# Output weights on VectorE alone, U of all quarters loaded at once, states made in one block, weight loads moved ahead of the turns of states

## The diff under test

VectorE makes all of W2; GpSimd keeps the low halves and the memsets. U has four buffers (the two new ones lie where the powers were, and later TO), so TO is cleared only after all states are made. CTT moves to another place. TensorE makes the states of the four quarters in one block behind `responses`, with two products of quarter 1 put ahead of them. VectorE's order changes: U evictions earlier, `conv_h(0)` and `conv_b(0)` inside the weight work, fewer scan steps ahead of `conv_b(1)`. At the start the C transposes, `squares`, the sine and the vectors change places. SP issues groups 15 and 16 ahead of `states_turn(0)` and `states_turn(1)`.

```diff
-M_RS = (1, 2, 5)
-M_CT, M_CB, M_S0 = 3, 6, 7
+M_CT = 1
+M_RS = (3, 4, 5)
+M_CB, M_S0 = 6, 7
...
-        UU = [at(f"U{b}", [P, CH, UW], D0 + 18560 + 4 * CH * UW * b) for b in range(2)]
+        UU = [at(f"U{b}", [P, CH, UW], (D0 + 18560, C0 + 16384)[b // 2] + 4 * CH * UW * (b % 2)) for b in range(4)]
... SP
+            conv_group(G_P2)
             conv_group(G_P2 + 1)
             sp.wait_ge(s_uz, 1)
-            sp.wait_ge(s_us[0], 32)
-            load_u(0)
+            for q in (0, 1):
+                sp.wait_ge(s_us[q], 32)
+                load_u(q, UU[q])
             conv_group(G_P2 + 2)
...
+            sp.wait_ge(s_uz, 2)
             for q in (2, 3):
                 sp.wait_ge(s_us[q], 32)
-                sp.wait_ge(s_md, M_IN(q - 2) + 4)
-                load_u(q)
+                load_u(q, UU[q])
+                conv_group(G_P2 + 1 + q)
             conv_group(G_P2 + 5)
-
+            sp.wait_ge(s_w2, 1)
+            sp.dma_start(w2scr, W2[:, :, :, HG:HG + P]).then_inc(s_w2s, 16)
+            conv_group(G_P2 + 6)
+            conv_group(G_P2 + 7)
+
+            sp.wait_ge(s_mf, M_G + 4)
             sp.wait_ge(s_z, 1)
...
-            for g in range(G_P2 + 7, G_P2 + 11):
+            for g in range(G_P2 + 8, G_P2 + 12):
                 conv_group(g)
             states_turn(0)
-            conv_group(G_P2 + 11)
-            states_turn(1)
...
                 if isinstance(i, int):
-                    states_turn(2 + j)
+                    states_turn((1, 3)[j])
                 sp.wait_ge(s_wl, i * 4 + (G_P3 + 2 * j))
                 load(1, tiles_of(woa, m), CT)
                 if isinstance(i, int):
+                    if j == 0:
+                        states_turn(2)
... GpSimd
-            power_rows(nc.gpsimd, own.link, W2, CTT, range(NJ // 2), CH + 1, MTP, -1,
-                       (lambda: None, lambda: lo(4, 0))).then_inc(s_w2, 1)
-            pool.wait_ge(s_mf, M_W1)
+            pool.wait_ge(s_xl1, NCH * DT)
+            pool.wait_ge(s_xsp, 16)
+            clear_u(0)
+            lo(4, 0)
+            lo(5, 1)
+            pool.wait_ge(s_mf, M_AP + 2)
+            clear_u(1)
+            for g in range(6, 10):
+                lo(g, g % 2)
+            pool.wait_ge(s_md, M_IN(CT))
             nc.gpsimd.memset(TO[:, :, :], 0.0).then_inc(s_z, 1)
... ScalarE
-            conv_hi(0, 1)
+            conv_hi(0, 2)
             tap(0)
-            conv_hi(0, 2)
...
+            conv_hi(1, 0)
+            conv_hi(1, 1)
+            va_hi(0)
+            for k in range(4):
+                evict_misc(M_G + k, GB[:, 4 * k:4 * k + 4, :],
+                           bank(M_G + k)[0:2 * HG, :].rearrange("p (j n) -> p j n", n=P))
             act.wait_ge(s_w2s, 16)
-            evict_states(0)
-            evict_states(1)
-            va_hi(0)
-            conv_hi(1, 0)
-            evict_states(2)
-            evict_states(3)
-            conv_hi(1, 1)
+            for q in range(CT):
+                evict_states(q)
... VectorE
-            conv_h(0)
+            power_rows(nc.vector, link, W1T, BB, range(NJ), CH, MT, 1, (lambda: None, lambda: conv_h(0))).then_inc(s_w1t, 1)
             conv_c(0)
-            conv_b(0)
+            power_rows(nc.vector, link, W2, CTT, range(NJ), CH + 1, MT, -1, (lambda: None, lambda: conv_b(0))).then_inc(s_w2, 1)
... TensorE
-            conv_product(0, 2)
+            conv_product(1, 0)
+            conv_product(1, 1)
             responses()
-            inputs_to_states(0)
-            inputs_to_states(1)
-            conv_product(1, 0)
-            inputs_to_states(2)
-            inputs_to_states(3)
-            conv_product(1, 1)
+            for q in range(CT):
+                inputs_to_states(q)
             conv_product(1, 2)
```

More of the change, by code:

```diff
@@ L754, in _ @@
             hi(1, 1, None)
+            squares(0)
             for t in range(3, 6):
@@ L757, in _ @@
             split_x(1)
-            squares(0)
+            squares(1)
             for t in range(6, 9):
@@ L779, in _ @@
                 last.then_inc(s_mf, 1)
-            rs_evict(2)
+            roots(0)
+            roots(1)
+            squares(2)
+            roots(2)
+            hi(2, 0, N_U + 1)
+            for c in range(3):
+                rs_evict(c)
             hi(3, 1, N_U + 2)
@@ L783, in _, with powers, conv_hi @@
             evict_misc(M_S0, S0[:, :, :, :], bank(M_S0)[:, 0:256].rearrange("p (c j b) -> p c j b", c=2, b=NB))
+            act.wait_ge(s_ang, 1)
+            copy(CS[:, :, :], KF[:, :, :], ACT.Sin).then_inc(s_sin, 1)
             store_u(0)
             store_u(1)
+            def powers(k):
+                r0, r1 = ((0, NPOW1), (NPOW1, NPOW))[k]
+                evict_misc(M_AP + k, APT[:, r0:r1, :], bank(M_AP + k)[:, 0:(r1 - r0) * NJ].rearrange("p (r j) -> p r j", j=NJ))
+            def conv_hi(q, part):
+                g = 3 * q + part
+                hi(G_P2 + g + 2, g % 2, N_P2 + g + 1)
             hi(4, 0, N_U + 3)
@@ L1115, in evict_u @@
                 last.then_inc(s_ev, 1)
+            evict_u(0)
+            evict_u(1)
             dve.wait_ge(s_sin, 1)
@@ L1177, in _ @@
             cmul(r(5, 0), r(1, 0), r(4, 0), 4)
+            evict_u(2)
             for k in range(3):
@@ L1180, in _ @@
             nc.vector.tensor_copy(Q1[:, 0, 0:1], AP[:, NPOW - 1, 0:1]).then_inc(s_pow, 1)
-            evict_u(2)
+            evict_u(3)
             dve.wait_ge(s_mf, M_AP + 1)
@@ L1192, in _ @@
             link(tt(BB[:, 1], BB[:, 1], mt, ALU.add))
[L1194 to L1202, removed]
             blk = S[:, :, :, 2 * NB:SW].rearrange("p j c (i b) -> p c j i b", i=CH)
@@ L1310, in va_lo @@
                 tt(tile(VA, VA_HI[q] + 1), TA[:, :], tile(VA, VA_HI[q]).bitcast(F32), ALU.subtract).then_inc(s_vl, 1)
-            conv_h(0)
+            power_rows(nc.vector, link, W1T, BB, range(NJ), CH, MT, 1, (lambda: None, lambda: conv_h(0))).then_inc(s_w1t, 1)
             conv_c(0)
-            conv_b(0)
+            power_rows(nc.vector, link, W2, CTT, range(NJ), CH + 1, MT, -1, (lambda: None, lambda: conv_b(0))).then_inc(s_w2, 1)
+            dve.wait_ge(s_md, M_G)
+            link(nc.vector.memset(BBP[:, :, :, :], 0.0))
+            for two in range(2):
+                rows = slice(two * NS, two * NS + NS)
+                last = nc.vector.tensor_copy(BBP[rows, :, :, two * HG:(two + 1) * HG], BB[rows, :, :, :])
+            last.then_inc(s_bbp, 1)
             va_lo(0)
             conv_h(1)
+            conv_c(1)
             dve.wait_ge(s_mf, M_IN(CT))
             nc.vector.memset(S[:, :, :, 0:1], 0.0)
-            scan_steps(1, 3)
-            conv_c(1)
-            scan_steps(3, 5)
+            scan_steps(1, 4)
             conv_b(1)
             va_lo(1)
-            scan_steps(5, 7)
+            scan_steps(4, 6)
             conv_h(2)
-            scan_steps(7, CH)
-            scan_levels(0, 2)
+            scan_steps(6, CH)
+            scan_levels(0, 1)
             conv_c(2)
-            scan_levels(2, 4)
+            scan_levels(1, 4)
             scan_samples()
@@ L1546, in x_turn @@
                         pe.wait_ge(s_xe[half], t)
-                    if t == 2 and half == 0:
+                    if t == 3 and half == 0:
                         pe.wait_ge(s_mf, M_VEC + 1)
@@ L1591, in _ @@
             pe.wait_ge(s_idn, 5)
-            x_turn(0)
-            x_turn(1)
+            for t in range(3):
+                x_turn(t)
             pe.wait_ge(s_vec, 16 * 8)
-            pe.wait_ge(s_xe[0], 2)
+            pe.wait_ge(s_xe[0], 3)
             b = misc(M_VEC)
@@ L1618, in _ @@
                 last.then_inc(s_md, 1)
+            u_chunk(1, 1, False)
+            u_chunk(0, 2, True)
+            rs_turn(0)
+            rs_turn(1)
             u_chunk(1, 2, False)
@@ L1645, in _ @@
             powers(0)
+            group(G_P2)
+            product(N_P2, N_P2, 0, DT, XH, XL)
             powers(1)
-            for part in range(2):
+            for part in (1, 2):
                 group(G_P2 + part)
-                product(N_P2 + part, N_P2 + part, part * D, DT, XH, XL)
+                product(N_P2 + part, N_P2 + part, (part % 2) * D, DT, XH, XL)
             pe.wait_ge(s_w1t, 1)
-            for s in range(8):
-                b = misc(M_W1 + s)
+            for k in range(8):
+                b = misc(M_W1 + k)
                 for j in range(4):
-                    c, jj = divmod(4 * s + j, NJ)
+                    c, jj = divmod(4 * k + j, NJ)
                     last = tr(b[:, j * P:(j + 1) * P], W1T[:, c, jj, :], IDN[:, :])
```

96 lines of the change are left out of this document (30 added, 66 removed).

## The computation

```
xn = RMSNorm(x);  [h | Bg | Cg | u | ga | gb] = xn @ w_in
za = W_out_a( Bg * dwconv3(Cg * h) )                       # mixer A, 512 channels
S5: 32 groups of 16 channels, each driving a 64-dim complex diagonal state
    s[t] = Abar s[t-1] + Bbar u[t];  y = Re(C s) + D u
    zb = (gelu(y) @ w_glu_a) * sigmoid(gelu(y) @ w_glu_b)
x = x + (sigmoid(ga) * za + sigmoid(gb) * zb) @ w_o
x = x + (gelu(dwconv3(a)) * b) @ w_down,  [a | b] = RMSNorm(x) @ w_up   # 2816 wide
x = x + sigmoid(RMSNorm(x) @ w_ple_gate) * (p @ w_ple);  y = RMSNorm(x)
```

## Where the time went without the edit

| | |
|---|---|
| median of 3 runs | 1643.93 us (1643.85 to 1646.84) |
| the profiled execution | 1646.19 us, its span 1644.4 us |
| TensorE busy | 1558.6 us (95%), 9919 matmuls |
| VectorE / ScalarE / GpSimd busy | 731.2 / 409.5 / 378.8 us |
| chain that ended last | TensorE 80%, VectorE 8%, issue 4%, SP queue 3%, ScalarE 2%, DMA 2% |
| mean granted TensorE clock | 0.977 |

### Profiler output for the unedited kernel

One profiled execution on the slowest core, in us unless ns is written; L12 is line 12 of the kernel. 1 busy time (PEld: TensorE's weight loads), 2 busy tenths in 40 slices (PEclk: granted clock), 3 DMA queues, 4 the chain that ended last, 5 costly groups with the idle time before them and its releaser, 6 DMA issues.

```text
span 1644.4 us, 23687 instructions
## 1 busy us (share of the span) xinstructions
PE 1558.6 (95%) x9919; PEld 1541.3 (94%) x9919; DVE 731.2 (44%) x769; ACT 409.5 (25%) x465; POOL 378.8 (23%) x158
## 2 busy tenths in 40 slices
PE   6858997899999999999999999999999999989997
PEld 6857897899999999999999999999999999988996
DVE  4896389222232223225434534435344353447344
ACT  5402211243233232223121211212112121135213
POOL 1161021012121222443131221312213112145110
PEclk9878998999999999999999999999999999999999
DMA  5413652723211112223020210202102021020003
GB/s 175 164 48 94 103 107 68 182 64 91 80 44 47 51 51 78 90 95 98 26 64 13 77 51 26 64 13 77 51 26 64 13 77 51 26 65 14 26 23 116
DMA packets 168481, 110.55 MB, mean 67 GB/s; under 512 B 19024, under 2 KB 159996, under 8 KB 168366
## 3 DMA queue, kind: packets, MB, share of 16 engines
q1 hardware_dynamic: 161778, 101.31, 22.3%
q10 hardware_dynamic: 6656, 8.57, 1.6%
HBM read 91.28 MB, written 17.51 MB: 66 GB/s over the span
## 4 chain that ended last, share of the span: by engine, by line
PE 80%; DVE 8%; issue 4%; SPq 3%; ACT 2%; DMA 2%; POOL 0%; ACTq 0%; DVEq 0%; POOLq 0%
PE PS L1514 59%; PE PS L1786 16%; PE PS L1729 2%; PE PS L1564 1%; DMA WST<-in_w_in 1%; SPq L439 1%; SPq L476 1%; DVE XL L1095 1%; PE PS L1666 0%; DVE S L1213 0%; DMA VEC<-in_ffn_conv_b 0%; PE PS L1552 0%; POOL WL L607 0%; DVE XT L1418 0%; DVE OUTT L1493 0%
## 5 line engine op out<-in xcount | busy, mean ns | idle before, releaser
L607 POOL TENSOR_TENSOR WL<-WST,WH 128x1024 fp32r<-128x1024 f32 x108 | 259.2, 2400 | 1121.3 <-ACT WH L677 1121.2
L1514 PE MATMUL PS<-XH,WH 128*128 128x344 f32 x1920 | 410.9, 323 | 26.9 <-POOL WL L607 14.6
L1514 PE MATMUL PS<-XL,WH 128*128 128x344 f32 x1920 | 409.1, 321 | 0.0
L1514 PE MATMUL PS<-XH,WL 128*128 128x344 f32 x1920 | 406.6, 320 | 0.0
L1514 PEld LDWEIGHTS PS<-XH,WH 128*128 128x128 f32 x1920 | 324.4, 189 | 29.0 <-issue 14.7
L1514 PEld LDWEIGHTS PS<-XL,WH 128*128 128x128 f32 x1920 | 326.5, 190 | 0.0
L1514 PEld LDWEIGHTS PS<-XH,WL 128*128 128x128 f32 x1920 | 321.4, 189 | 0.0
L677 ACT ACTIVATE WH<-WST 128x1024 fp32r<-128x1024 f32 x108 | 110.2, 1021 | 347.8 <-PE PS L1514 217.4
L1418 DVE TENSOR_TENSOR XT<-PS,XT 128x1032 f32<-128x1032 f32 x88 | 108.2, 1230 | 83.2 <-PE PS L1786 83.2
L1786 PE MATMUL PS<-GH,DHW 128*128 128x344 f32 x528 | 113.7, 324 | 5.4 <-DVE GL L1412 4.4
L1786 PE MATMUL PS<-GL,DHW 128*128 128x344 f32 x528 | 112.4, 321 | 0.0
(11 more groups left out here) (275 smaller groups left out, 1762.3 us busy)
## 6 DMA issues: line engine op xcount, KB each, us to landing
WST<-in_w_up SPq DMA_DIRECT2D x44, 512.0 KB, 3.8
WST<-in_w_in SPq DMA_DIRECT2D x32, 512.0 KB, 4.6
DST<-in_w_down SPq DMA_DIRECT2D x11, 1024.0 KB, 5.0
xscr<-XT SPq DMA_DIRECT2D x1, 4128.0 KB, 14.5
U<-uscr SPq DMA_DIRECT2D x64, 64.0 KB, 3.6
WST<-in_w_o SPq DMA_DIRECT2D x8, 512.0 KB, 4.5
WST<-in_w_ple_gate SPq DMA_DIRECT2D x8, 512.0 KB, 4.0
out_y_prompt<-OUTT SPq DMA_DIRECT2D x8, 512.0 KB, 2.8
```

The lines of the kernel that those rows point to most:

```text
L607: nc.gpsimd.tensor_tensor(WL[:, w], WST[:, slot, 0:tiles * P], WH[:, w].bitcast(F32), ALU.subtract).then_inc(s_wl, 1)
L1514: last = mm(PS[:, 3 * (n % 2) + c, 0:TN], ww[:, w], xx[:, cols], start=(k == 0 and r == 0), stop=(k == ks - 1 and r == 2))
```

## Timing with the edit

The kernel now needs 2.1% less time.

The changed kernel takes 1609.2 us (median of four runs, 1607.9 to 1611.67) beside 1643.89 us of the kernel before on the same chip: ratio 0.9786 [0.9775, 0.9798], 34.7 us faster. The forecast was 1604 with 1588 to 1622.

A forecast was written before the change was run, and what follows sets the result against it. TensorE's waits before 340 us were the time to be had, the largest behind VectorE and GpSimd blocking each other. 10 + 25 + (2.0 - 3.5) - 0.5 + 7 - 0.5 = 39.5 us gave a 1604 us median, range 1588 to 1622.

The forecast's parts named there:

- Step 1: At the start: reordered transposes remove waits for the vectors, RS and other roots; 10 us gained, bounds 6 and 12.
- the 0.8 for the last root: At the start: `rs_turn(2)` would wait about 0.8 us for the last root, which ScalarE reaches after the third `squares`.
- Step 2: GpSimd no longer makes W2, U evictions and `conv_h(0)` move ahead; net 25 us gained, bounds 15 and 30.
- Step 3: VectorE alone makes W2: margins of 1 and 2 us before TensorE needs its results, so nothing charged.
- Rival (b): VectorE becomes the bound: half or all of its 12 large operations collide, 1616 to 1628 us; chance 0.18.
- Step 4: States of all quarters together: 2.0 us wait goes, load 10 behind the W2 store costs 3.5, bounds 0 and 7.
- Rival (c): TensorE stays at its low clock level after the joined states: slower, 1672 us; chance 0.04.
- Steps 5 and 6: TO cleared after the states, group 12's load a tie, 0.5 us charged; 6 us wait for the scan stays.
- step 7: Weight loads of groups 15 and 16 ahead of the turns: output-bank wait 2 for 9.1 us, gain 7, bounds 0 and 9.
- rival (d): The scan sets the outputs and its 6 us wait grows by what came before: 1630 or 1644 us; chance 0.03.
- Late U: Loads of U 2 and 3 for the outputs end some 8 us later, 7 of it slack; 0.5 us charged.
- Rival (a): Margins hold and the new waits don't come: 14 us come back, 1590 us; chance 0.2.

## Afterwards

### Why the prediction was right, and by how much each step was off

The time lay 5.2 us over the forecast. The terms were off in both directions and in part cancelled: that the sum came so close is in part luck.

- **Step 1, 10 forecast, 5.3 measured.** The waits for RS and the vectors went. The failing term is the 0.8 for the last root, which measured 2.9. I put it down to ScalarE's `squares`; it ends with VectorE's reciprocal, behind the exponential, whose six operations take 3.92 us for 1.84 because GpSimd's low half of group 2 lies beside them. VectorE's timeline after, and GpSimd's:

```profile
48.13 3.92 DVE L1031 SCALAR_TENSOR_TENSOR E<-E,E 16x128 f32<-16x128 f32 x6
...
52.90 0.18 DVE L1057 RECIPROCAL SSQ<-SSQ 128x3 f32<-128x3 f32 x1
```

```profile
49.56 2.35 POOL L603 TENSOR_TENSOR WL<-WST,WH 128x1024 fp32r<-128x1024 f32 x1 [28.07 <-ACT WH L680]
```

  Behind that wait the clock was at its low level (0.50 from 53 to 60 us), and the transposes of the buffers and of S0 took 2.93 and 3.56 us for 1.76 and 2.12 before. The sum had nothing for these 2.6 us. The wait for the x tiles also grew from 5.0 to 6.4 over two tiles. With the root moved `u_product(2)` started 2.7 us earlier, of which chance can have made up to 2.
- **Step 2, 25 forecast, 24.3 measured.** The wait that I set next, for `evict_u(2)`, came with 3.9 for 2.6 (2.8 in the second trace of the same kernel), and the product behind it took 13.48 us. The reason is only half as I put it: "GpSimd no longer makes W2" is not needed. With W2 split as before but behind the low half of group 6, and with the load of group 10 ahead of the store, the time is the same; with the half ahead of group 4 it is 12.9 us worse; in the kernel before, with only group 4 freed and VectorE's order as before there is no gain at all.
- **Step 3, 0 forecast.** VectorE's chain came some 5 us later than I had it at its start and on time at its end:

```profile
87.28 2.12 DVE L1117 TENSOR_TENSOR TA<-PS,RS 128x384 f32<-128x384 f32 x3
...
101.76 2.29 DVE L362 TENSOR_TENSOR W1T<-BB,APT 128x2048 f32<-128x2048 f32 x1 [0.41 <-DMA uscr<-US]
...
106.41 4.37 DVE L366 TENSOR_TENSOR W1T<-W1T,MT 128x2048 f32<-128x2048 f32 x1
...
113.14 1.23 DVE L1174 TENSOR_TENSOR TA<-PS,RS 128x1032 f32<-128x1032 f32 x1
...
143.01 2.56 DVE L371 TENSOR_TENSOR W<-W,MT 128x2304 f32<-128x2304 f32 x1
```

  W2 was ready at 145.6 (145 forecast), with one collision of twelve. `conv_h(0)` came at 114.4 in place of 109.2, but TensorE was as late. "No margin" was right: with product 4 5 us earlier the wait for `conv_h(0)` appears. Rival (b) asked for six collisions; the low halves fell beside evictions and pauses instead, or were held up themselves (3.88 and 2.84 us for 2.40).
- **Step 4, -1.5 forecast, +2.2 measured with step 3.** The load behind the store of W2 was as late as forecast, at `hi(10)` even 3 us later. SP's and ScalarE's timelines:

```profile
145.59 0.67 SPq L466 DMA_DIRECT2D w2scr<-W  x1
146.32 7.72 SPq L389 DMA_DIRECT2D WST<-in_w_in  x2
```

```profile
157.25 1.06 ACT L680 ACTIVATE WH<-WST 128x1024 fp32r<-128x1024 f32 x1 [12.35 <-DMA WST<-in_w_in]
```

  It lands 10.9 us after its issue, and issued ahead of the store it is no longer waited for. The rule of the Trainium skill (DMA: Bandwidth & Descriptors, Queues, rings and completion order) agrees with this pair, 10.9 us behind the store and 4.2 ahead of it. The pair does not tell the order in the ring from DMA engines that are busy with the store; no run puts the load on another queue. The mis-sized term is what it costs: TensorE came to G some 6 us later than I had it (155.04 for 149), and waited 1.1, not 3.5. Rival (c) is out: product (1,2) behind the joined states took 11.58 us.
- **Steps 5 and 6, -0.5 forecast, -4.6 measured.** "The 6 us wait stays" failed: it is 8.7. VectorE is busy 73.52 of 78.95 us there; from the end of the states to the first output it takes 78.9 to 79.1 us in the changed kernel and in the runs that change the start, W2 or the order of the last product alike. It is a chain of its own, and one product fewer beside it leaves TensorE idle. The term that was too small is the scan: 70 us to the first store of scanned states for 66 counted, with the way out and back 8.9 for 9, against 70.3 of TensorE's products and waits for 69. Of these 4 us, 2.2 are the collision that step 7 put there, as the run with step 7 undone shows (76.8 us in place of 79). That the wait grows by what comes ahead of it was rival (d)'s mechanism, at about a tenth of its price (2.7 us of some 26). The load of group 12, a tie in the forecast at 0.5, cost 1.65 at its low half.
- **Step 7, 7 forecast, 10.2 measured.** The wait for YST did not fall to 2, it went whole, all 11.0 us. ScalarE's `hi(16)` starts before TensorE is through the outputs of quarter 0, 37 us earlier than in the earlier trace rows:

```profile
254.45 1.06 ACT L680 ACTIVATE WH<-WST 128x1024 fp32r<-128x1024 f32 x1 [18.79 <-DMA WST<-in_w_in]
```

- **Late U, -0.5 forecast, -2.8 measured.** The last load of U ends its issue at 289 and TensorE waits 2.4 for it until 291.50. The outputs behind it run at a clock of 0.76 (290 to 297), and then the clock is full again (1.00 from 297 to 303). The gate product at 304.75 took 13.17 us behind another wait, 1.85 for its own low half. The chain after, products of 72 matmuls as in the earlier trace rows:

```profile
89.55 13.48 PE PS L1514 x72
...
132.38 11.38 PE PS L1514 x72
...
304.75 13.17 PE PS L1514 x72
```

  I had 7 us of slack there, counted against the outputs' old dates; since step 7 made the outputs earlier, that slack was spent; with step 7 undone U is not waited for. In the second trace of the changed kernel the wait for U is 3.1 and that product takes 11.64 behind a wait of 0.50, so part of the 2.8 differs from one execution to the next.

The sum was closer than its terms: 4.7, 4.1, 2.3 and 0.7 us too much, 11.8 in all, against 3.7 and 3.2 too little, 6.9 in all. Rival (a) is out, since the waits for `evict_u(2)`, G and SC all came.

### What to carry to other kernels

Ask of a shared job not which engine does it but what is queued behind it: here W2 could be made by one engine or by two at the same time of the kernel, once the load behind its store was out of the way, and its place in GpSimd's queue alone decided 12.9 us. When a wait goes, walk the stream of the engine that released it to the next thing that TensorE asks of it, since that is often the new bound; and when a stage is made earlier, count the slack of the loads behind it against its new dates. Put a small load ahead of a big store on the same queue: that was worth 8.9 us where the store came late (1618.11 to 1609.22), and nothing that the runs can tell where it came early.

### What the runs showed of the hardware

- An operation of VectorE with two inputs in SBUF beside one of GpSimd costs both. With W2 split, VectorE's on W2 (128x1152) took 3.30 to 3.73 us in place of 1.36, and GpSimd's on W2 took 3.45 to 3.68 beside these and 4.21 to 4.60 beside VectorE's on W1T (128x2048), in place of 2.3. What VectorE loses hardly depends on its own size, since it is about one operation of GpSimd: 16x128 went from 0.28 to 2.32, 128x2048 from 2.29 to 4.37. That GpSimd pays as well was new to me.
- A short wait can be enough for a product at the low clock: behind waits of 1.85 and 1.98 us for a low half (in the changed kernel and in the run with `evict_u(2)` early) a product took 13.17 us in place of 11.4 to 11.6 (granted clock 0.55 from 305 to 308 us in the changed kernel); I had counted that for waits of 4 us or more. The length of the wait does not settle it: behind waits of 2.8 us (the run with the store of turn 3 ahead) and 3.1 us (the run with `evict_u(2)` early) products took 11.63 and 11.61.
